# Query up-projection moved ahead of the gate blocks, key and value up-projection behind them; head outputs turned inside the last attention steps

## The diff under test

The order of weight blocks changes: the three query up-projection blocks come ahead of the gate blocks in8 to in11, and the four key and value blocks behind them. The third turn of the latents (`cl.2`) comes behind one unit of products instead of ahead of it. The turns of the first four head outputs (`oa.0`, `oa.1`) move into the last two attention steps, and units are filled between the remaining turns; for this the fills of DA_FILL and the first of MLA_FILL change. VectorE's rotation of the shared key part moves from ahead of the attention into steps 2 and 4, and that of the queries from steps 7 and 8 to 3 and 5. Nothing is computed differently.

```diff
--- before.py
+++ after.py
@@ -64,12 +64,13 @@
 
 
 
-DA_FILL = [(1, 1, 1)] * 5 + [(1, 2, 1), (0, 0, 1)] + [(0, 1, 1)] * 3
-MLA_FILL = [1] * (HEADS + 2)
+DA_FILL = [(1, 1, 1)] * 6 + [(0, 1, 1)] * 3 + [(0, 1, 0)]
+MLA_FILL = [0] + [1] * 9
 IDX_FILL = [1] * 5 + [0] * 3
 RET_FILL = [1] * 9
 DSA_FILL = [2, 1, 0, 1, 0, 2, 1, 1, 1, 1]
-ROTATED_AT = (7, 8)
+ROTATED_AT = (3, 5)
+KEY_ROTATED_AT = (2, 4)
 
 
 EARLY_AFTER = (36, 37, 38, 49, 52, 56, 57, 59, 62, 63, 64, 65, 66, 67, 68, 69)
@@ -132,10 +133,10 @@
 
 
 
-    order = [(f"in{n}", DK, "act") for n in (0, 1, 2, 3, 6, 7, 4, 5, 8, 9, 10)]
+    order = [(f"in{n}", DK, "act") for n in (0, 1, 2, 3, 6, 7, 4, 5)]
     order += [(f"uq{n}", QR // P, "act") for n in range(3)]
+    order += [(f"in{n}", DK, "act") for n in range(8, 12)]
     order += [(f"ukv{n}", KVR // P, "act") for n in range(4)]
-    order += [("in11", DK, "act")]
     order += [(f"{n}", DK, "dve") for n in ("pa0", "pa1", "pb0", "pb1", "wo0", "wo1")]
     order += [("FFN", 6 * N_FFN, None)]
     order += [(f"jn{n}", DK, "act") for n in range(9)]
@@ -176,9 +177,13 @@
             order.append((f"qk{h + 2}", "act"))
         if 1 <= h <= HEADS:
             order.append((f"dap{h - 1}", "act"))
+        if h == HEADS + 1:
+            order.append(("oa.1", "dve"))
         if 2 <= h:
             order.append((f"dao{h - 2}", "dve"))
-    order += [(f"oa.{g}", "dve") for g in range(4)]
+        if h == HEADS:
+            order.append(("oa.0", "dve"))
+    order += [("oa.2", "dve"), ("oa.3", "dve")]
     order += [(f"mr{g}", "act") for g in range(2)]
     order += [("kr", "act")]
     order += [(f"mq{h}", "act") for h in range(2)]
@@ -1162,8 +1167,8 @@
             turned_copy("bv", [(probs_t[0:HEADS, 1, :], bank_of("bv")[0:HEADS, 0:SC_W], 1.0)])
             turned_hi("cl.0", b_hi, 0, 2)
             turned_hi("cl.1", b_hi, 2, 2)
+            fill(1)
             turned_hi("cl.2", b_hi, 4, 1)
-            fill(1)
 
             def ada_out(n0, n1):
 
@@ -1188,6 +1193,8 @@
                 if i + 2 < HEADS:
                     q_and_k_out(f"qk{i + 2}", i + 2, DA_HD ** -0.5)
                 fill(DA_FILL[i][0])
+                if i == HEADS + 1:
+                    turned_hi("oa.1", a_hi, 2, 2)
                 if i < HEADS:
                     exps(i, 2)
                 fill(DA_FILL[i][1])
@@ -1198,16 +1205,24 @@
                 if i >= 2:
                     act.wait_ge(turned, TURNS[f"dao{i - 2}"][0] + 1)
                     squares(f"da{i - 2}", [bank_of(f"dao{i - 2}")[:, P * t:P * t + P] for t in range(NT)])
+                if i == HEADS:
+                    turned_hi("oa.0", a_hi, 0, 2)
                 fill(DA_FILL[i][2])
-            for g in range(4):
-                turned_hi(f"oa.{g}", a_hi, 2 * g, 2)
 
 
             scale = MLA_QK ** -0.5
-            for g in range(2):
+
+            def rope_out(g):
                 turned_copy(f"mr{g}", [(va[0][:, g * W:(g + 1) * W], bank_of(f"mr{g}"), scale)])
+
+            turned_hi("oa.2", a_hi, 4, 2)
+            fill(1)
+            turned_hi("oa.3", a_hi, 6, 2)
+            rope_out(0)
+            rope_out(1)
             turned_copy("kr", [(kr_t[a][a * ROPE:(a + 1) * ROPE, :], bank_of("kr")[a * ROPE:(a + 1) * ROPE, 0:S], 1.0)
                                for a in range(2)])
+            fill(1)
             q_and_k_out("mq0", 0, scale)
             q_and_k_out("mq1", 1, scale)
             for i in range(HEADS + 2):
@@ -1813,18 +1828,23 @@
                                                  scalar=rstd(name, t), in1=small[:, gain:gain + n], op0=ALU.mult,
                                                  op1=ALU.mult)
                     i.then_inc(lat_ready, 1)
-            for t in range(NT):
-                rotate1(lat[:, t, QR + KVR:C_W].rearrange("p (g a n) -> p g a n", g=1, a=2), t, 1)
             fill(2)
-            for g, nk in ((0, 2), (1, 2), (2, 1)):
-                turned_lo(f"cl.{g}", b_hi, b_lo, 2 * g, nk)
+            turned_lo("cl.0", b_hi, b_lo, 0, 2)
+            turned_lo("cl.1", b_hi, b_lo, 2, 2)
+            fill(1)
+            turned_lo("cl.2", b_hi, b_lo, 4, 1)
             fill(0, "in5")
 
 
             for i in range(HEADS + 2):
                 fill(DA_FILL[i][0])
+                if i == HEADS + 1:
+                    turned_lo("oa.1", a_hi, a_lo, 2, 2)
                 if i < HEADS:
                     row_maxima(i, 2)
+                if i in KEY_ROTATED_AT:
+                    t = KEY_ROTATED_AT.index(i)
+                    rotate1(lat[:, t, QR + KVR:C_W].rearrange("p (g a n) -> p g a n", g=1, a=2), t, 1)
                 if i in ROTATED_AT:
                     t = ROTATED_AT.index(i)
                     dve.wait_ge(evac["act"], BLOCKS["uq2"][4])
@@ -1865,11 +1885,15 @@
                                                      scalar=rstd(f"da{n}", t), in1=small[:, SM_DA:SM_DA + P],
                                                      op0=ALU.mult, op1=ALU.mult)
                     j.then_inc(freed["dve"], 1)
+                if i == HEADS:
+                    turned_lo("oa.0", a_hi, a_lo, 0, 2)
                 fill(DA_FILL[i][2])
             for a in range(2):
                 dve.memset(kr_t[a][(1 - a) * ROPE:(2 - a) * ROPE, :], 0.0).then_inc(halves_clear, 1)
-            for g in range(4):
-                turned_lo(f"oa.{g}", a_hi, a_lo, 2 * g, 2)
+            turned_lo("oa.2", a_hi, a_lo, 4, 2)
+            fill(1)
+            turned_lo("oa.3", a_hi, a_lo, 6, 2)
+            fill(1)
 
 
             for i in range(HEADS + 2):
@@ -2656,11 +2680,16 @@
             pe.matmul(b[0:HEADS, 0:SC_W], rel_bias[:, :], probs_t[0:BUCKETS, 0, :], start=True, stop=True)\
               .then_inc(turned, 1)
             pe.wait_ge(lat_ready, 2 * NT)
-            turn_rows("cl", lambda t, k: col(lat[:, t, :], k), 5)
+            for g in range(2):
+                turn_all(f"cl.{g}", [col(lat[:, t, :], k) for k in (2 * g, 2 * g + 1) for t in range(NT)])
             fill(1)
+            turn_all("cl.2", [col(lat[:, t, :], 4) for t in range(NT)])
 
             def turn_qk(h):
                 turn_all(f"qk{h}", [qkv[:, t, c + h * P:c + (h + 1) * P] for c in (0, D) for t in range(NT)])
+
+            def turn_heads(g):
+                turn_all(f"oa.{g}", [head_out[:, t, k, :] for k in (2 * g, 2 * g + 1) for t in range(NT)])
 
             pe.wait_ge(roped_qk, 1)
             turn_qk(0)
@@ -2669,7 +2698,11 @@
             for i in range(HEADS + 2):
                 if i + 2 < HEADS:
                     turn_qk(i + 2)
+                if i == 0:
+                    pairs_freed("cl.2")
                 fill(DA_FILL[i][0])
+                if i == HEADS + 1:
+                    turn_heads(1)
                 if i < HEADS:
                     pe.wait_ge(freed["act"], TURNS[f"qk{i}"][2])
                     if i >= 1:
@@ -2678,8 +2711,6 @@
                         rows_j = slice(DA_HD * j, DA_HD * (j + 1))
                         m = scores(sco[:, j, :], qk_t[rows_j, i, 0:S], qk_t[rows_j, i, S:2 * S])
                     m.then_inc(scored, 1)
-                if i == 3:
-                    pairs_freed("cl.2")
                 fill(DA_FILL[i][1])
                 if 1 <= i <= HEADS:
                     pe.wait_ge(mixed, i)
@@ -2690,18 +2721,21 @@
                     if h == 0:
                         pe.wait_ge(evac["act"], BLOCKS["in5"][4])
                     weigh(f"dao{h}", probs_t[:, h % 2, :], [va[t][:, h * P:(h + 1) * P] for t in range(NT)], P)
+                if i == HEADS:
+                    turn_heads(0)
                 fill(DA_FILL[i][2])
+            qh = [qb[:, t, :].rearrange("p (h n) -> p h n", h=HEADS) for t in range(NT)]
+
+            def turn_rope(g):
+                turn_all(f"mr{g}", [col(q_roped[n % 2], 2 * g + n // 2) for n in range(4)])
+
+            turn_heads(2)
+            fill(1)
             pe.wait_ge(freed["dve"], TURNS["dao7"][2])
-            turn_rows("oa", lambda t, k: head_out[:, t, k, :])
-
+            turn_heads(3)
             pe.wait_ge(roped, 1)
-            pe.wait_ge(evac["act"], BLOCKS["ukv3"][4])
-            qh = [qb[:, t, :].rearrange("p (h n) -> p h n", h=HEADS) for t in range(NT)]
-            for g in range(2):
-                b = turn_bank(f"mr{g}")
-                for n in range(4):
-                    i = pe.transpose(b[:, n * P:(n + 1) * P], col(q_roped[n % 2], 2 * g + n // 2), ident)
-                i.then_inc(turned, 1)
+            turn_rope(0)
+            turn_rope(1)
             b = turn_bank("kr")
             for t in range(NT):
                 i = pe.transpose(b[:, t * P:(t + 1) * P], k_roped[t], ident)
@@ -2712,6 +2746,8 @@
                 turn_all(f"mq{h}", [qh[t][:, h, 0:NOPE] for t in range(NT)]
                          + [kvb[t][:, 2 * P * h:2 * P * h + P] for t in range(NT)])
 
+            fill(1)
+            pe.wait_ge(evac["act"], BLOCKS["ukv3"][4])
             turn_mq(0)
             turn_mq(1)
```

## The program it belongs to

```python
z = h @ w_in[l]
qa, ka, va, cq, ckv, k_rope, g_a, g_b = jnp.split(z, offs, axis=-1)
...
oa = o1 - lam.astype(o1.dtype) * o2
oa = rms_norm(oa, da_subln[l]) * (1.0 - lambda_init)
y_a = merge_heads(oa) @ w_proj_a[l]

cq = rms_norm(cq, q_a_norm[l])
qb = split_heads(cq @ w_uq[l], MLA_HEADS)
qb_nope = qb[..., :MLA_NOPE_DIM]
qb_rope = rope(qb[..., MLA_NOPE_DIM:], positions)
ckv = rms_norm(ckv, kv_a_norm[l])
kv = split_heads(ckv @ w_ukv[l], MLA_HEADS)
kb_nope = kv[..., :MLA_NOPE_DIM]
vb = kv[..., MLA_NOPE_DIM:]
kb_rope = rope(k_rope[:, None, :, :], positions)
...
ob = chunk_causal_attention(qb_full, kb_full, vb, MLA_QK_DIM ** -0.5)
y_b = merge_heads(ob) @ w_proj_b[l]
merged = jax.nn.sigmoid(g_a) * y_a + jax.nn.sigmoid(g_b) * y_b
x = x + rms_norm(merged @ w_o[l], ln_mix_post[l])
```

## Where the time went without the edit

| | us |
|---|---|
| median of 3 runs | 1000.68 (1000.46 to 1001.8) |
| the profiled execution's own time | 1001.17 |
| its span | 999.5 |
| TensorE busy | 932.6 (93%) |
| VectorE busy | 689.2 (69%) |
| ScalarE busy | 523.1 (52%) |
| GpSimd busy | 247.0 (25%) |

### One profiled run, no edit

How to read it: one execution, slowest core, us unless ns; L and a number is a source line. 1 busy time by engine, 2 the same in 40 slices (tenths; PEclk the granted TensorE clock), 3 DMA queues, 4 the chain that set the end, 5 groups by cost and what they waited for, 6 DMA issues and landing times. The chain is left out here.

```text
span 999.5 us, 12650 instructions
## 1 busy us (share of the span) xinstructions
PE 932.6 (93%) x4334; PEld 745.4 (75%) x4334; DVE 689.2 (69%) x933; ACT 523.1 (52%) x814; POOL 247.0 (25%) x228
## 2 busy tenths in 40 slices
PE   5998999889999999999989998997999979999895
PEld 3887776678786888888768885686677668877684
DVE  4858467857867577777675443897577865786983
ACT  3656567656356343434454455545344464675661
POOL 3696026599612011110037000023100100000001
PEclk9999899999999999999999999898999999999998
DMA  8655836445565899997546644343234274997951
GB/s 277 185 150 188 269 125 187 173 156 178 197 216 161 288 297 328 298 325 257 190 127 203 194 165 167 104 148 106 74 143 169 69 266 135 320 335 238 322 211 43
DMA packets 116149, 199.47 MB, mean 200 GB/s; under 512 B 6361, under 2 KB 63761, under 8 KB 115841
## 3 DMA queue, kind: packets, MB, share of 16 engines
q1 hardware_dynamic: 110192, 177.00, 53.8%
q0 software_dynamic: 5904, 21.78, 6.5%
HBM read 197.70 MB, written 2.62 MB: 200 GB/s over the span
## 5 line engine op out<-in xcount | busy, mean ns | idle before, releaser
L1528 DVE TENSOR_TENSOR w_lo<-raw,w_hi 128x1024 fp32r<-128x1024 f32 x220 | 287.2, 1316 | 137.9 <-ACT w_hi L990 135.2
L990 ACT ACTIVATE w_hi<-raw 128x1024 fp32r<-128x1024 f32 x220 | 229.5, 1058 | 123.3 <-PE lin L2401 94.7
L2399 PE MATMUL lin<-w_hi,a_hi 128*128 128x512 f32 (+2 forms) x632 | 252.6, 400 | 3.5 <-DVE w_lo L1528 1.7
L2401 PE MATMUL lin<-w_hi,a_lo 128*128 128x512 f32 (+2 forms) x632 | 246.1, 389 | 0.0
L2400 PE MATMUL lin<-w_lo,a_hi 128*128 128x512 f32 (+2 forms) x624 | 242.3, 388 | 0.0
L2399 PEld LDWEIGHTS lin<-w_hi,a_hi 128*128 128x128 f32 x632 | 120.8, 191 | 31.1 <-issue 3.2
L2401 PEld LDWEIGHTS lin<-w_hi,a_lo 128*128 128x128 f32 x632 | 120.5, 191 | 25.0
L2400 PEld LDWEIGHTS lin<-w_lo,a_hi 128*128 128x128 f32 x624 | 119.4, 191 | 22.3
L862 POOL TENSOR_SCALAR stat<-stat 128x2 f32<-128x2 f32 (+1 forms) x31 | 10.8, 347 | 504.3 <-ACT idk_t L1103 444.4
L2578 PE MATMUL turn<-cst,arena 128*128 128x128 f32 x230 | 35.4, 292 | 22.4 <-DVE arena L1717 8.5
L2578 PEld LDWEIGHTS turn<-cst,arena 128*128 128x128 f32 x230 | 27.0, 148 | 33.5 <-DMA cst<-in_constants_dram 7.8
(11 more groups left out here) (474 smaller groups left out, 1766.8 us busy)
## 6 DMA issues: line engine op xcount, KB each, us to landing
raw<-in_w_in_dram SPq DMA_DIRECT2D x76, 512.0 KB, 4.5
arena<-in_w_ada_dram POOLq DMA_DIRECT2D x32, 512.0 KB, 6.0
raw<-in_w_ffn_gate_dram SPq DMA_DIRECT2D x22, 512.0 KB, 5.1
raw<-in_w_ffn_up_dram SPq DMA_DIRECT2D x22, 512.0 KB, 5.9
raw<-in_w_ffn_down_dram SPq DMA_DIRECT2D x22, 512.0 KB, 4.5
rows<-in_w_ada_dram SPq DMA_DIRECT2D x16, 512.0 KB, 3.9
raw<-in_w_o_dram SPq DMA_DIRECT2D x16, 512.0 KB, 4.1
raw<-in_w_gate_dram SPq DMA_DIRECT2D x16, 512.0 KB, 3.9
```

The lines of the kernel that those rows point to most:

```text
L990: act.activation(w_hi[:, s, :], raw[:, s, :], ACT.Copy).then_inc(hi_ready, 1)
L1528: dve.tensor_tensor(w_lo[:, s, :], raw[:, s, :], w_hi[:, s, :].bitcast(F32), ALU.subtract)\
L2399: pe.matmul(dst, l_hi, r_hi, start=start, stop=False)
L2401: return pe.matmul(dst, l_lo, r_hi, start=False, stop=stop)
```

## A guess before measuring

TensorE was taken to set the pace, through idle stretches and slow clock. Latents 4.5, attention steps 1 and heads' turns 2.5, less 2 given back, make 6 us won: 994.7 us, range 990.5 to 999.5 us.

## Measured

The edit hardly moved the run time (-0.37%).

| | before | after |
|---|---|---|
| median | 1000.68 us (998.78 to 1003.4, 7 runs) | 997.19 us (992.9 to 998.69, 7 runs) |
| the profiled execution's own time | 1001.17 us | 998.07 us |
| its span | 999.5 us | 996.0 us |

The ratio of after to before is 0.9963, with a 95% interval of 0.9946 to 0.9979: faster by 0.2 to 0.5%. The forecast was 994.7 us (990.5 to 999.5).

A forecast was written before the change was run, and what follows sets the result against it.

The forecast's parts named there:

- The latents: Around the third latent turn: most of a 3.0 us TensorE gap and 2.9 us of lost clock should go, worth about 4.5 us.
- Both terms: At the latents: the 3.0 us wait before the third turn and the 2.9 us of lost clock rate behind it.
- The late attention steps: Idle of 3.0 us at 172 to 180 and 1.4 us at 188 to 196: about 2 us won, counted as 1 us net.
- rotations in emptier steps: Late attention steps: moving query rotations there, with full gate units in place of an empty fill, should win about 2 us.
- the short query units would starve the first steps: First attention steps: TensorE runs dry and the clock falls there, with a late hand-over wait, about 1003 us; slower 0.10.
- The turns of the heads' outputs: Idle of 2.9 us and 1.7 us of slow clock there: units between the turns should hide about 2.5 of 4.6 us.
- the emptied first MLA step: First MLA step, left without its unit: gives back about 1 us.
- contention or new waits on banks: No place named: contention or new bank waits give back about another 1 us.
- The clock: TensorE's clock: 0.64 for 8 us behind the latents' gap, 2.9 us lost; 0.79 at the heads' turns, another 1.7 us.
- the DMA queues and GpSimd would not take the gain back: End of this stage: GpSimd and the DMA queues do not set it, so what TensorE wins should stay won.

## Looking back

### Why the prediction was right, but for the size of one step

**What the change won, and why.** The main cause is at the turn of the latents. With only that part of the change (the third latent turn behind one unit of products, and two key rotations taken off VectorE ahead of it) the kernel took 996.11 us, ratio 0.9954 (0.9937 to 0.9970). With everything but that part it took 1000.45 us, ratio 0.9999 (0.9988 to 1.0009). The whole change measured 0.9963 (0.9946 to 0.9979). So all of the gain that can be seen comes from there. TensorE had stood 3.0 us because a PSUM bank was held until VectorE, busy with two rotations and two weight remainders, took the low part from it; the granted clock was then 0.64 for 8 us. After the change 0.5 us of idle time is left, the clock there is 1.00, and the first scores start 5.3 us earlier. Each half alone left part of the wait: with the turn alone moved, three waits of 0.98, 0.25 and 0.75 us stayed and the kernel took 998.11 us; with the rotations alone moved, a wait of 1.57 us stayed and it took 998.08 us.

**The latents (forecast: 4.5 us won).** Right, and a little small: 5.3 us by the start of the first scores, 4.6 us by the time of the kernel with that part alone (0.46% of 1001 us). Both terms were right in kind. The wait shrank by 2.5 us, with 0.5 us left ahead of the first heads where 1 us was forecast, and the rest is the clock: the 12 matmuls of the unit behind the gap took 5.3 us at 0.43 us apart before, and take 2.8 us now.

**The late attention steps (forecast: 1 us net).** About right in size, by the trace: the stretch from the first to the last differential scores took 65.7 us instead of 67.2 us, and TensorE's waits in it fell from 3.5 to 2.0 us. The reason given, that rotations in emptier steps would win, did not hold. The 1.4 us of idle time of before at 188 to 196 us, which the forecast put down to VectorE rotating queries, were for the most part a wait of 1.70 us that ended when ScalarE had emptied a bank of products. With the query rotations put back into steps 7 and 8 this stretch was no longer, 65.4 us, and the kernel took 995.05 us, ratio 0.9959 (0.9939 to 0.9979). What differs from before in this stretch is the order of the blocks and the fills of the steps: the four kernels that have both took 65.4 to 65.7 us for it, the four without them 67.0 to 67.5 us. Which of the two wins the 1.5 us was not tried apart, and it does not show in the time: with all but the change at the latents the kernel was no faster than before. That the short query units would starve the first steps, which was the strongest way to the slower side, did not happen: TensorE had no wait in steps 0 to 2; the first were 0.77 us at the start of step 3 and 1.20 us at the start of step 5, both for a bank that ScalarE had not yet emptied.

**The turns of the heads' outputs (forecast: 2.5 us won of 4.6 us, with about 2 us given back).** The 2.5 us are the step that failed. The kernel with the heads turned behind the attention, as before, and all else changed, took 996.79 us, ratio 0.9957 (0.9944 to 0.9971): the turns inside the last steps won nothing that can be seen. Of the 4.6 us, 2.9 were idle time and 1.7 slow clock. The units between the turns hid 1.3 us of waits (3.0 us with the heads turned behind, 1.7 us in after), and of the clock nothing came back: it was 0.79 from 204 to 212 us before and after. So the 2.5 us measured 1.3 us.

The price was foreseen. The forecast counted 1 us for the emptied first MLA step and about 1 us for contention or new waits on banks; the waits were 1.01 us in the second MLA step and 0.94 us for the bank at the first early turn. How well the first of them fits is in part luck: that wait was 0.19 us with the query rotations late (with others of 0.4 to 0.7 us in the steps behind it), and there was none with all but the change at the latents, though the first MLA step was as empty there. With 1.3 us hidden and 1.9 us of new waits this step was a small loss instead of 0.5 us won net, too little for the times to show.

What the forecast had no term for is the clock behind the new wait (below). The wait of 1.72 us for the mixed probabilities in step 8 was not foreseen either. It stands as well where the heads are turned behind, so it comes with the new order and fills. But it is not a new cost of its own size: the two waits of before in step 8, 1.70 us for ScalarE and 0.26 us for the mixed probabilities, sum to 2.0 us.

**The clock (forecast: 2.9 us back at the latents, some of 1.7 us at the heads' turns).** Right at the latents, wrong for the whole stretch. From the windows between 92 and 220 us, 8 us times what is missing to full clock sums to 5.1 us before ((0.07 + 0.36 + 0.21) x 8) and to 5.1 us after ((0.01 + 0.42 + 0.21) x 8). These products also count slow clock during idle time, which costs nothing, so the cost is better read from the matmuls. In the profiled execution of after the clock was low from 188.6 us on, behind waits of 1.72 and 0.94 us that ended 2.5 us apart, and stayed at half speed for a unit of products:

```profile
188.63 1.12 PE L2602 MATMUL turn<-cst,arena 128*128 128x128 f32 x4 [0.94 <-ACT probs_t L1096]
...
189.97 0.63 PE L2424 MATMUL lin<-w_lo,b_hi 128*128 128x512 f32 x1
190.40 0.63 PE L2425 MATMUL lin<-w_hi,b_lo 128*128 128x512 f32 x1
...
194.66 0.62 PE L2602 MATMUL turn<-cst,arena 128*128 128x128 f32 x4
...
197.88 0.39 PE L2644 MATMUL turn<-arena,probs_t 128*128 128x128 f32 x2
```

These matmuls start 0.43 us apart instead of 0.23 us. The turn and the unit took 6.0 us (188.63 to 194.66), the next turn and unit at full clock 3.2 us (194.66 to 197.88): 2.8 us lost. With the 1.4 us by which the waits grew (from 5.0 to 6.4 us) this is the 4.2 us that the hand-over took longer.

The waits alone do not tell when this happens. With all but the change at the latents the same two waits, 1.72 and 0.94 us, stood as far apart, and the slow clock cost 1.6 us (the turn and unit took 4.8 us instead of 3.2 us). With the query rotations late the waits were 2.14 and 0.53 us, 2.1 us apart, and the clock stayed at 1.00 from 188 to 196 us. With the heads turned behind, the wait of 1.72 us stood alone and the clock stayed at 1.00 too. What decides it is open, and so is how often a run of after pays for it; its runs lie between 992.9 and 998.7 us.

**The sum.** 6 us were forecast and 3.5 us measured, inside the range. The latents were put at 4.5 us and gave 4.6 us. All the rest was put at 1.5 us net, and with all but the change at the latents the kernel won 0.1 us (between 1.2 us won and 0.9 us lost). What is then left of the difference, about 1 us, is within the intervals. In the trace the same sum reads 5.3 us won at the latents, 1.5 us in the attention steps and 0.9 us behind the last MLA scores, less 4.2 us at the hand-over. That the DMA queues and GpSimd would not take the gain back held: from the last MLA scores to the end the two profiled executions differ by 0.9 us of 750 us.

### What to carry to other kernels

Where TensorE waits for a PSUM bank, look at what the slower of the bank's two readers does ahead of it: small work that nobody needs yet (here two rotations that only MLA reads) can hold the bank, and moving it and putting a unit of other products into the wait are two halves of one cure. When a wait is filled with a unit taken from a later step, charge that step for it, and look for the next holder of the same bank: here 1.3 us hidden at one place came back as 1.9 us at two others. When a clock gain is forecast, look for where the clock may fall instead: here some 2.4 us of clock won behind the latents stood beside 2.8 us lost at another place in one execution, and the sizes of the waits ahead did not tell which executions would pay.

### What the runs showed of the hardware that was not expected

A small VectorE instruction can take as long as the GpSimd instruction beside it. The timeline of before, where the key rotations ran:

```profile
94.11 1.34 POOL L818 TENSOR_TENSOR arena<-rows 128x512 f32<-128x512 f32 x1
...
94.23 1.29 DVE L815 TENSOR_TENSOR tmp<-arena,trig 128x64 f32<-128x64 f32 x1
...
96.03 0.22 DVE L815 TENSOR_TENSOR tmp<-arena,trig 128x64 f32<-128x64 f32 x1
...
96.75 2.36 DVE L1528 TENSOR_TENSOR w_lo<-raw,w_hi 128x1024 fp32r<-128x1024 f32 x2
```

The same rotation product of 64 columns took 1.29 us while GpSimd's product ran, and 0.22 us once it had ended. The query rotation's product of 512 columns shows the same: 2.41 us at 185 us, beside a GpSimd product of 2.41 us, and 0.68 us at 194 us with no such product running. When the rotations were moved away, the instruction that took their place paid instead, as after shows:

```profile
94.23 3.42 DVE L1543 TENSOR_TENSOR w_lo<-raw,w_hi 128x1024 fp32r<-128x1024 f32 x2
```

Two weight remainders in a row took 3.42 us there, against 2.36 us before. So of the 2.5 us that the rotations had taken on VectorE, only 1.5 us came out as an earlier low part. The Trainium skill, "GPSIMD Engine Reference", section "1. Specifications", lists the SBUF interfaces of GpSimd as shared with VectorE, with contention for VectorE instructions that have two SBUF inputs; by that rule, this trace agrees, with 1.29 us against 0.22 us.

TensorE's clock was at half speed for 6.0 us behind two waits of 1.72 and 0.94 us, neither of them long. The same two waits in another kernel left it there for about 3.7 us, and waits of 2.14 and 0.53 us in a third left it at full speed. The Trainium skill, "TensorE: Matmul & The Clock Gate", section "A second HAM failure mode: psum-queue depth-cycling", tells of a kernel whose frequent short idle times between groups of matmuls let the clock swing between its two levels (1.2 and 2.4 GHz). This trace shows one such fall, with 0.58 of full speed over the 8 us from 188 us on, and matmuls 0.43 us apart where they are 0.23 us apart at full clock.
